# Attention on one core: where a head pair's value products and inverse stand among the next pair's transposes

### Which function is being tuned?

```python
def attend(q, k, v):
    s = jnp.einsum('bqhe,bkhe->bhqk', q, k).astype(F32) * ATTN_SCALE
    pr = jax.nn.softmax(s, axis=-1).astype(v.dtype)
    return jnp.einsum('bhqk,bkhv->bqhv', pr, v)
```

### Which lines change?

The value products of key tile 0, 1, 2, 3 and of the last key tile with the context stand behind the transposes of units 1, 3, 4, 6 and 8 (counted from 0) of the next pair. The inverse stands ahead of the transposes of unit 5, behind the scores of unit 7. ScalarE takes it in its unit 4, and VectorE makes the pair's output in its unit 9 instead of 6. The last pair is as before.

```diff
-VALUES_AT = 6
+VALUES_AT = {1: (0, 1), 3: (1, 2), 4: (2, 3), 6: (3, 4), 8: (4, TT)}
+INVERSE_AT, OUTPUT_AT = 5, 9
...
-                if i >= PER_PAIR + VALUES_AT:
-                    pe.wait_ge(s_bcd, (i - VALUES_AT) // PER_PAIR)
+                if i >= PER_PAIR + INVERSE_AT:
+                    pe.wait_ge(s_bcd, (i - INVERSE_AT) // PER_PAIR)
...
-                if i > PER_PAIR and i % PER_PAIR == VALUES_AT:
-                    values(i // PER_PAIR - 1, 0, 3)
-                    inverse(i // PER_PAIR - 1, i)
-                    values(i // PER_PAIR - 1, 3, TT)
+                p, at = i // PER_PAIR - 1, i % PER_PAIR
+                if p >= 0 and at == INVERSE_AT:
+                    inverse(p, i)
                 if i >= len(UNITS) - 3:
                     pe.wait_ge(s_prob, i)
                     spin(4, (i - 1) % 2)
                 probabilities_T(i)
+                if p >= 0 and at in VALUES_AT:
+                    values(p, *VALUES_AT[at])
...
-                if i > PER_PAIR and i % PER_PAIR == VALUES_AT - 1:
+                if i > PER_PAIR and i % PER_PAIR == INVERSE_AT - 1:
                     take_inverse(i // PER_PAIR - 1)
...
-                if p and i % PER_PAIR == VALUES_AT:
+                if p and i % PER_PAIR == OUTPUT_AT:
                     take_output(p - 1)
```

### Where does the old version spend its time?

How to read it: one execution, slowest core, us unless ns; L and a number is a source line. 1 busy time by engine, 2 the same in 40 slices (tenths; PEclk the granted TensorE clock), 3 DMA queues, 4 the chain that set the end, 5 groups by cost and what they waited for, 6 DMA issues and landing times.

```text
span 1046.3 us, 11771 instructions
## 1 busy us (share of the span) xinstructions
PE 987.6 (94%) x4340; PEld 588.9 (56%) x4340; DVE 515.8 (49%) x1018; ACT 232.9 (22%) x464; POOL 264.7 (25%) x268
## 2 busy tenths in 40 slices
PE   8999999999899999999999999999999998878785
PEld 7666566655555677777777777745574333322231
DVE  3478651246645345567667555537673322222223
ACT  3223430134545311111111111111111222111121
POOL 0333210112630223445365334200010211211201
PEclk9999999999999999999999999999999999998998
DMA  9844355000000371221312411274379999999995
GB/s 369 338 155 180 131 216 207 1 6 2 1 1 1 101 292 51 84 68 51 101 51 70 163 60 61 80 280 163 113 293 366 337 403 399 398 427 399 403 407 175
DMA packets 37770, 193.67 MB, mean 185 GB/s; under 512 B 7674, under 2 KB 12602, under 8 KB 27856
## 3 DMA queue, kind: packets, MB, share of 16 engines
q1 hardware_dynamic: 32944, 182.31, 45.3%
q0 software_dynamic: 4624, 10.06, 3.9%
q10 hardware_dynamic: 144, 0.52, 0.1%
HBM read 185.50 MB, written 14.09 MB: 191 GB/s over the span
## 4 chain that ended last, share of the span: by engine, by line
PE 80%; DMA 11%; DVE 3%; issue 2%; ACT 1%; SPq 1%; POOL 0%; POOLq 0%; DVEq 0%; ACTq 0%
PE psum L1113 23%; PE psum L1331 7%; PE psum L869 7%; PE psum L1147 7%; PE psum L1189 7%; DMA r_bv<-in_w_e 4%; PE psum L1347 4%; PE psum L963 3%; DMA r_w<-in_w_ada 3%; PE psum L1047 3%; DMA r_w<-in_w_e 2%; PE psum L1063 2%; PE psum L1074 2%; PE psum L992 2%; DMA r_w<-h_scratch,tab 2%
## 5 line engine op out<-in xcount | busy, mean ns | idle before, releaser
L1113 PE MATMUL psum<-r_h,r_w 128*128 128x320 f32 x512 | 143.6, 433 | 0.0
L2607 POOL TENSOR_TENSOR r_w<-r_w 128x512 f32<-128x512 f32 x64 | 84.6, 1330 | 221.8 <-PE psum L1113 155.6
L1113 PEld LDWEIGHTS psum<-r_h,r_w 128*128 128x128 f32 x512 | 97.1, 190 | 40.6 <-issue 0.3
L1113 PE MATMUL psum<-r_ys,r_w 128*128 128x320 f32 x384 | 111.2, 432 | 0.0
L1113 PEld LDWEIGHTS psum<-r_ys,r_w 128*128 128x128 f32 x384 | 73.0, 190 | 30.4
L1616 ACT ACTIVATE r_bv<-r_bv 128x320 f32<-128x320 f32 x64 | 30.1, 470 | 239.1 <-DVE r_bv L2144 239.1
L2635 POOL DMA_INDIRECT out_y<-r_bv,tab x17 | 26.8, 1576 | 201.8 <-DVE r_bv L2408 201.8
L1189 PE MATMUL psum<-r_w,r_bv 128*128 128x512 f32 x160 | 72.2, 597 | 0.0
L2153 DVE TENSOR_TENSOR r_t<-psum,r_t 128x320 f32<-128x320 f32 x112 | 52.3, 484 | 9.3 <-PE psum L1147 7.9
L2144 DVE TENSOR_TENSOR sqbuf<-psum,r_bv 128x320 f32<-128x320 f32 x32 | 15.7, 492 | 64.3 <-PE psum L1113 64.3
L2130 DVE SCALAR_TENSOR_TENSOR r_t<-r_bv,r_t 128x320 f32<-128x320 f32 x48 | 46.7, 974 | 1.2 <-ACT r_bv L1616 1.2
(11 more groups left out here) (461 smaller groups left out, 2009.3 us busy)
## 6 DMA issues: line engine op xcount, KB each, us to landing
r_a<-in_w_ada SPq DMA_DIRECT2D x8, 2048.0 KB, 8.7
r_w<-in_w_gate SPq DMA_DIRECT2D x32, 512.0 KB, 4.7
r_a<-in_w_e SPq DMA_DIRECT2D x6, 2048.0 KB, 31.4
r_c<-in_w_e SPq DMA_DIRECT2D x5, 2048.0 KB, 30.5
r_c<-in_w_e SPq DMA_DIRECT2D x8, 1024.0 KB, 34.8
r_w<-in_w_e SPq DMA_DIRECT2D x4, 2048.0 KB, 34.5
r_ys<-in_w_e SPq DMA_DIRECT2D x4, 2048.0 KB, 36.0
r_bv<-in_w_e SPq DMA_DIRECT2D x4, 2048.0 KB, 37.0
```

Of the source, the lines that this page charges most:

```text
L1113: ins = mm(gate_bank(u, n), w[:, k, :], x[:, k, :], start=(k == 0), stop=(k == HK - 1))
L2607: g.tensor_tensor(w_mix[n], x, y, op).then_inc(s_wm, 1)
```

### What were the times without the change?

| what | us |
|---|---|
| median of 3 runs | 1052.89 (1051.62 to 1052.94) |
| profiled execution | 1048.16 |
| its span | 1046.3 |
| TensorE busy | 987.6 (94%) |
| chain of waits: scores (L1047, L1048), transposes (L1063), values (L1074), share of 272 to 365 us | 30.2% and 6.9%, 22.3%, 19.1% |
| VectorE copy of a full unit's transposes (L546), mean of one | 0.82 |
| ScalarE copy of the same (L1606), mean of one | 0.70 |
| ScalarE exponentials of a full unit (L1592), mean of one | 0.79 |

### Did it help?

The edit cost 0.66% of the run time.

The changed kernel takes 1059.62 us (1057.58 to 1060.36, five runs) against 1052.89 us before: ratio 1.0066, 95% interval 1.0048 to 1.0085. That is 6.7 us slower, more than twice the forecast 3.0 us and outside the range.

The account below looks back on a forecast made before the run. TensorE was taken to bound the attention stage; net losses in pairs two to four, 0.9 + 0.9 + 1.6 = 3.4 us, less 0.4 us for overlapping waits, gave 1055.9 us, range 1052.3 to 1058.2.

Parts of the forecast that it names:

- TensorE bounds the loop, so only its gaps count and every new gap is paid: Attention stage: TensorE works 18.88 of 20.00 us, so only its gaps can be won and each new gap costs in full.
- The gap behind the inverse: Sixth unit's transposes directly behind the inverse, which writes the same bank: TensorE idles about 1.0 us a pair.
- The gap at the seventh unit's transposes: They wait for ScalarE's 0.70 us copy of the sixth's, covered only by a 0.2 us score product: 0.8 us a pair.
- The gain: Eighth unit's 0.74 us transpose wait covered by a value product, plus 0.4 us of small waits: 1.1 us a pair.
- The splitting: Cutting the block of value products into separate pieces costs perhaps 0.2 us a pair.
- The last pair, forecast 1.6 us: Fourth pair: clock-keeping matmuls already fill the 0.74 us gap, net loss about 1.6 us; late gate weights add at most some tenths.
- The 0.4 us taken off for overlapping waits: Deduction of 0.4 us from the summed 3.4 us over pairs two to four, for waits that overlap.
- The other side: New gaps let the score-maximum-exponential chain run ahead; other waits vanish, 2.3 against 2.0 us a pair: 1052.0 us; faster 0.10.

### Why the prediction missed

The direction was right, the size was not: 3.0 us were forecast and 6.7 us measured (ratio 1.0066, interval 1.0048 to 1.0085); the traces, from the second pair's unit 1 to the first gate product, show 7.2 us. The main cause is TensorE time in two parts, the new idle gaps around the inverse (0.90 + 0.62 us a pair of heads) and the price of splitting the value block (about 1.7 us a pair); the forecast had the first and nearly left out the second. A pair took 23.87 us instead of 22.09.

- **TensorE bounds the loop, so only its gaps count and every new gap is paid.** The gaps are paid: putting one value product between the inverse and the transposes behind it closed the 0.90 us gap and took 1.04 us off a pair of the changed kernel. Nothing gave the gain back later in the loop. But gaps are not all that counts, as TensorE's own time grew by the splitting, below.
- **The gap behind the inverse, forecast 1.0 us a pair.** Right: 0.90 us. The transposes behind the inverse (the broadcast of the inverse row sums) waited for ScalarE's copy of the same PSUM bank. With the inverse alone moved, a pair took 23.28 us instead of 22.09 and the kernel 1056.27 us against 1052.75.
- **The gap at the seventh unit's transposes, forecast 0.8 us.** Right in kind, 0.62 us in size: they wait for ScalarE's copy of the sixth unit's transposes.
- **The gain, forecast 1.1 us a pair.** The 0.74 us gap ahead of the eighth unit's transposes is gone, and so is a wait of 0.32 us of the scores for ScalarE's exponentials in pairs two and three. With the two gaps (1.52 us) and the splitting (1.68 us, next point) a pair would be 3.20 us longer; it is 1.78 us longer, which leaves about 1.4 us for all that was won, by estimate.
- **The splitting, forecast 0.2 us a pair.** This is the term that failed; no row stood behind it. A value product is four half-width matmuls in the trace (64 columns of weights), and the inverse is twenty of them. Before, they stood in one block a pair; the change makes six groups of it, five of values and the inverse alone. In the kernel before, four dummy full-width matmuls cost 1.39 us more a pair between the value products than ahead of them, 24.37 against 22.98 us, with the same instructions and no other engine involved: 0.35 us a break. The weights of the next full-width matmul load only when the value matmuls are done, 0.81 us after the last weight load instead of 0.28 us inside the block. The Trainium skill has a rule on this in "TensorEngine Tiling (Array Packing)", Key Properties: "Changing tiling mode (not just tile) drains the TensorE". The value products are such a mode, two tiles of 64 columns side by side (128x64 in the trace), between full-width transposes and scores; the trace agrees, at 0.35 us a round trip. The five groups of values make four breaks. The fifth is the inverse's own: with the inverse alone moved, a pair grew by 1.19 us, 0.29 us more than the gap; that this is a break's price is argued and not tested apart. Together 1.39 + 0.29 = 1.68 us a pair, by estimate. The terms hold in another kernel: with the values in one group behind the seventh unit's transposes and the inverse where the change puts it, they make 0.90 + 0.62 + 0.29 - 0.74 = 1.07 us, and 1.11 us was measured (23.20 against 22.09). Against that kernel, parting the values cost 23.87 - 23.20 = 0.67 us a pair, net of the waits that the single products cover.
- **The last pair, forecast 1.6 us and some tenths for the gate weights.** From the transposes of its unit 1 to the first gate product it lost 3.7 us (340.07 to 363.39 us before, 346.09 to 373.12 us after). The 0.74 us gap was already filled by clock-keeping matmuls (dummies that keep TensorE busy), as forecast, so the 1.52 us of gaps and the 1.68 us of splitting stand nearly whole. The gate weights came 0.46 us late, as forecast.
- **The 0.4 us taken off for overlapping waits.** Nothing in the runs bears it out.

The other side, that the new gaps let the score chain run ahead and all other waits vanish, did not come about. With both gaps but the values in one group the 0.32 us waits stayed; they were gone only where a value product stood behind the ninth unit's transposes (index 8). With 1.5 us of splitting more a pair, the sum of the forecast would have been about 3.4 + 3 x 1.5 = 7.9 us; smaller gaps and a larger gain than forecast brought it down to the 7.2 us of the trace.

What stays open: how the 0.35 us divide exactly between entering and leaving the half-width mode (by the starts at least 0.17 and 0.13 us), and which small waits besides the 0.74 and 0.32 us make up the 1.4 us won.

### What carries over to other kernels?

Before you cut a block of matmuls into pieces to fill gaps with, compare the tile shape of the pieces with that of their neighbours: if it differs, price each return (0.35 us here, against gaps of some 0.1 us that the pieces were to fill, and one of 0.74 us that was worth it). A product that passes through a buffer which the next step needs must have work of the same engine behind it, long enough for the copy (0.70 us and some 0.2 us around it); moving that work elsewhere moves the wait into the open. When you split or reorder, list what stood ahead of and behind each piece and what it covered: with three value products taken from the front of the block, the inverse behind them had to wait 0.66 us for ScalarE's copy, which the forecast for that kernel had left out.

### What did the hardware show that I had not expected?

A change between full-width and half-width matmuls cost 0.35 us for the way there and back in these fp32 products, at a granted clock of 1.00, although no engine waited for another. In the profile it hides under TensorE's busy time: the rows of the matmuls show no idle time. Only their starts (1.01 us for a single group, 0.88 us for as many matmuls in a block) and the idle time of the weight loads (0.81 against 0.28 us, put down to "issue") tell it.
